# All rows of the V table are added by TensorE, none by VectorE, in a decoder layer with gathered experts

## The chip, the cores and the metric

One core of one Trainium2 chip runs the whole program. The metric is the device time of one execution in microseconds (us), median of three runs. The engines are named as in the profile: PE is TensorE, DVE is VectorE, ACT is ScalarE, POOL is GpSimd, SP is SyncE.

## The reference

One inference step of a one-layer decoder in float32 on 1024 prompt positions and 8 sample positions of width 1024. After a mixer (window attention and a convolution) comes the part in which the change lies, a product-key expert layer, and then a gated addition:

```python
def one(xc):
    q = (xc @ w_pq).reshape(PEER_CHUNK, PEER_HEADS, 2, D_HALF)
    s = jnp.einsum('nhpd,pkd->nhpk', q, sub_keys).astype(jnp.float32)
    s1, i1 = lax.top_k(s[:, :, 0], PEER_TOPK)
    s2, i2 = lax.top_k(s[:, :, 1], PEER_TOPK)
    ...
    top_s, pos = lax.top_k(cand, PEER_TOPK)
    eid = jnp.take_along_axis(cid, pos, axis=-1)
    g = jax.nn.softmax(top_s, axis=-1)
    act = jax.nn.gelu(jnp.einsum('nhkd,nd->nhk', u_tab[eid], xc).astype(jnp.float32), approximate=False)
    w = (g * act).astype(xc.dtype)
    return jnp.einsum('nhk,nhkd->nd', w, v_tab[eid])
...
x = x + peer(rmsnorm(x, norm_ffn), peer_wq, peer_sub_keys, peer_u, peer_v)
gate = jax.nn.sigmoid(rmsnorm(x, norm_ple) @ w_ple_gate)
return x + (p @ w_ple_proj) * gate
```

Each token has 8 heads with 16 experts, so 128 choices, each with one row of 1024 numbers of the table U and one of V (16384 rows each, 4 KB a row).

## The kernel before

The first 560 us or so are the mixer, which the change doesn't touch. `experts` then works on 8 tiles of 128 prompt tokens, t = 0 to 7, and on the 8 sample tokens. For each tile and each choice k it needs one gathered U row per token and one gathered V row per token: a gather fetches 128 rows of 4 KB into one slot of `rows` (128 partitions x 1024). Below, "a U row" and "a V row" mean such a slot, and V3 is that of k = 3.

A U row is used by `dot` (L1323): DVE multiplies it with the normed tokens, which lie in PSUM as `HP`, and sums. A V row is added with the weight w(t, k). There are two ways to do that. On PE (`add_row`, L1501) ACT first writes a diagonal matrix of the 128 weights (`diagonal`, L1128, four slots in `diag`), and two matmuls of 128x128 by 128x512 accumulate it times the row into `VA` in PSUM. On DVE (`add_row`, L1326) one `scalar_tensor_tensor` adds weight times row to `xf`, the residual of the tile in SBUF. `by_vector(t, k)` says which: DVE takes every fourth row of tiles 0 to 6 and every second of tile 7. `finish_x2` (L1337) adds `VA` and `xf`.

The order is written out by hand. Step s (0 to 6) adds the V rows of tile s and takes the dots of tile s + 1, one of each in turn: V row i, U row i of the next tile. In step 0 the U rows start 16 later. Step 7, the last, has only the V rows of tile 7, with eight U rows of the sample tokens before V36 and eight V rows of theirs before V60. POOL issues all gathers in this order (L1058). The slots form a ring of 11: gather number n waits until the row of gather n - 11 has been used, by the semaphore and count in `freed`, and POOL waits in order.

Beside the rows, fixed positions i (or j) of a step carry the ranking of tile s + 2, on PE `turn_h` at 36, `queries` at 42, 58, 74, 90 and `key_scores` four later; on DVE `choose_lists` at 54, 70, 86, 102 and `choose_pairs` at 58, 74, 90, 106. In step 0 the ranking of tile 1 comes first: DVE `choose(1, 0)` at i = 2 and `choose(1, 1)` at 6, then the lists and pairs of parts 2 and 3 at 24 to 44, PE its queries at 10 and 26. From step 1 on, the finish of tile s - 1 lies in i = 1 to 34: `finish_x2` at 1, `turn_p` at 4, `ple_product` at 8, `turn_h3` at 12, the two halves of `gate_product` at 18 and 24 on PE, `finish_norm` at 8, `finish_gain` at 15, `finish_sum` at 34 on DVE. In step 7 the same is done for the sample tokens at 60 to 96. Every engine works through its list in order, so what stands behind a block waits.

Of the kernel before, what the change touches and what calls it, by code (L numbers as in the profile page):

```python
# [6 lines left out]
ALU = mybir.AluOpType  # L7
# [7 lines left out]
NT = SEQ // P  # L15
# [20 lines left out]
CHOICES = PH * TOPK  # L36
# [5 lines left out]
DIAGS = 4  # L42
HEAD = 16
LAST = NT - 1
SAMPLE = NT
U_SAMPLE, V_SAMPLE = 36, 60


def by_vector(t, k):

    return k % 2 == 1 if t == LAST else k % 4 == 3


def v_turn(t, k):

    mine = by_vector(t, k)
    return sum(by_vector(t, i) == mine for i in range(k))


PE_ROWS = [sum(not by_vector(t, k) for k in range(CHOICES)) for t in range(NT)]  # L60
DVE_ROWS = [CHOICES - n for n in PE_ROWS]


def step_base(s):
# [12 lines left out]
def vrow_turn(t, k):  # L77
    if t == 0:
        return step_base(0) + (k if k < HEAD else HEAD + 2 * (k - HEAD))
    if t < LAST:  # L80
        return step_base(t) + 2 * k
    return step_base(t) + k + (NB if k >= U_SAMPLE else 0) + (NB if k >= V_SAMPLE else 0)
# [788 lines left out]
def experts(nc, ident, eps, norm_cols, arena, main_end, ahead_end, x1, p_prompt, p_sample, peer_u, peer_v,  # L871
# [5 lines left out]
    with ExitStack() as ctx:  # L877
        def sem(name):
            return ctx.enter_context(nc.semaphore(name))
# [13 lines left out]
        weights = take(2, CHOICES)  # L893
# [21 lines left out]
        rows = take(RING, D)  # L915
        xf = take(2, D)
# [20 lines left out]
        lists_read, chosen_ready = sem("lists_read"), sem("chosen_ready")  # L937
        gate_shifted, gexp_ready, gates_ready = sem("gate_shifted"), sem("gate_exp_ready"), sem("gates_ready")
        landed = [sem(f"rows_landed{i}") for i in range(RING)]
        u_used, vp_used, vd_used = sem("u_rows_used"), sem("v_rows_used_pe"), sem("v_rows_used_dve")  # L940
        gelu_ready, weights_ready, diag_ready = sem("gelu_ready"), sem("weights_ready"), sem("diag_ready")
        xf_landed = [sem(f"xf{i}_landed") for i in range(2)]
        p_landed, x2_ready, x2_rms, h3_ready = sem("p_landed"), sem("x2_ready"), sem("x2_rms"), sem("h3_ready")
# [15 lines left out]
        def slot(turn):  # L959
            return turn % RING  # L960

        def landing(turn):
            return landed[turn % RING], 16 * (turn // RING + 1)

        def pe_count(t, k):
            return sum(PE_ROWS[:t]) + v_turn(t, k)

        def dve_count(t, k):
            return sum(DVE_ROWS[:t]) + v_turn(t, k)

        freed = {}
        for t in range(NT):
            for k in range(CHOICES):
                freed[u_turn(t, k)] = (u_used, t * CHOICES + k + 1)
                freed[vrow_turn(t, k)] = (vd_used, dve_count(t, k) + 1) if by_vector(t, k) else (vp_used, pe_count(t, k) + 1)
        for n in range(NB):
            freed[sample_turn(0, n)] = (dots8_ready, n + 1)
            freed[sample_turn(1, n)] = (s_added, n + 1)
# [112 lines left out]
        def _(act):  # L1091
# [34 lines left out]
                nc.scalar.activation(gelu, dots[:, t % 2, :], ACT.Gelu).then_inc(gelu_ready, 1)  # L1126

            def diagonal(t, k):  # L1128
                n = pe_count(t, k)
                if n >= DIAGS:  # L1130
                    act.wait_ge(vp_used, n - DIAGS + 1)
                act.wait_ge(weights_ready, t + 1)
                nc.scalar.activation(diag[:, n % DIAGS, :], ident[:, :], ACT.Copy,  # L1133
                                     scale=weights[:, t % 2, k:k + 1]).then_inc(diag_ready, 1)
# [37 lines left out]
            for s in range(LAST):  # L1172
                f, q = s - 1, s + 2
                place_h(s + 1)
                gelu_of(s)
                for i in range(CHOICES + head(s)):
                    j = i - head(s)
                    if s == 0:
                        for p in range(2, PARTS):
                            if i == 16 * p - 21:  # L1180
                                take_queries(1, p)
                            if i == 16 * p - 18:
                                take_scores(1, p)
                        if i == 50:
                            exponentials(1)
                    else:
                        if i == 4:
                            x2_square(f, P)
                        if i == 6:
                            take_pT(f, P)  # L1190
                        if i == 10:
                            take_ple(f, P)
                        if i == 27:
                            gate_sigmoid(f, P)
                    if j == 14:
                        rank_norm(q, hT_flat)
                    if j == 38:
                        take_hT(q)
                    for p in range(PARTS):
                        if j == 43 + 16 * p:  # L1200
                            take_queries(q, p)
                        if j == 47 + 16 * p:
                            take_scores(q, p)
                    if j == 114:
                        exponentials(q)
                    if i < CHOICES and not by_vector(s, i):
                        diagonal(s, i)

            gelu_of(LAST)
            for i in range(CHOICES):  # L1210
                if i == 4:
                    x2_square(LAST - 1, P)
                if i == 6:
                    take_pT(LAST - 1, P)
                if i == 10:
                    take_ple(LAST - 1, P)
                if i == 27:
                    gate_sigmoid(LAST - 1, P)
                if i == 52:
                    act.wait_ge(dots8_ready, NB)  # L1220
                    nc.scalar.activation(gelu8, dots8, ACT.Gelu).then_inc(gelu_ready, 1)
                if i == 68:
                    x2_square(SAMPLE, NB)
                if i == 72:
                    take_pT(SAMPLE, NB)
                if i == 76:
                    take_ple(SAMPLE, NB)
                if i == 92:
                    gate_sigmoid(SAMPLE, NB)
                if i == 106:  # L1230
                    take_pT(LAST, P)
                if i == 110:
                    take_ple(LAST, P)
                if not by_vector(LAST, i):
                    diagonal(LAST, i)
            x2_square(LAST, P)
            gate_sigmoid(LAST, P)

# [3 lines left out]
        def _(dve):  # L1242
# [80 lines left out]
                nc.vector.tensor_tensor_reduce(out=row, in0=row, in1=HP[:, :], scale=1.0, scalar=0.0, op0=ALU.mult,  # L1323
                                               op1=ALU.add, accum_out=dots[:, t % 2, k:k + 1]).then_inc(u_used, 1)

            def add_row(t, k):  # L1326
                turn, n = vrow_turn(t, k), dve_count(t, k)
                dve.wait_ge(*landing(turn))
                if v_turn(t, k) == 0:
                    dve.wait_ge(weights_ready, t + 1)  # L1330
                    dve.wait_ge(xf_landed[t % 2], (t // 2 + 1) * 16)
                else:
                    dve.wait_ge(vd_used, n)
                nc.vector.scalar_tensor_tensor(out=xf[:, t % 2, :], in0=rows[:, slot(turn), :], scalar=weights[:, t % 2, k:k + 1],  # L1334
                                               in1=xf[:, t % 2, :], op0=ALU.mult, op1=ALU.add).then_inc(vd_used, 1)

            def finish_x2(f):  # L1337
                x = xf[:, f % 2, :]
                dve.wait_ge(vp_used, sum(PE_ROWS[:f + 1]))
                dve.wait_ge(vd_used, sum(DVE_ROWS[:f + 1]))  # L1340
                TT(x, VA[:, :], x, ALU.add).then_inc(x2_ready, 1)  # L1341

            def finish_norm(f, R):
# [32 lines left out]
            for s in range(LAST):  # L1376
                f, q = s - 1, s + 2
                for i in range(CHOICES + head(s)):
# [37 lines left out]
                        shift_gates(q)  # L1416
                    if j == 120:
                        normalise_gates(q)
                    if i < CHOICES and by_vector(s, i):
                        add_row(s, i)  # L1420
                    if j >= 0:
                        dot(s + 1, j)

            for i in range(CHOICES):
# [9 lines left out]
                if i == U_SAMPLE:  # L1434
                    dve.wait_ge(hbc_landed, NB * 16)
                    for n in range(NB):
                        turn = sample_turn(0, n)
# [3 lines left out]
                                                       op1=ALU.add, accum_out=dots8[:, n:n + 1]).then_inc(dots8_ready, 1)  # L1441
# [13 lines left out]
                    finish_gain(SAMPLE, NB)  # L1455
                if i == 96:
                    finish_sum(SAMPLE, NB)
                if by_vector(LAST, i):
                    add_row(LAST, i)
            finish_x2(LAST)  # L1460
            finish_norm(LAST, P)
            finish_gain(LAST, P)
# [3 lines left out]
        def _(pe):  # L1466
# [32 lines left out]
                last.then_inc(sc_ready, 1)  # L1499

            def add_row(t, k):  # L1501
                turn, n = vrow_turn(t, k), pe_count(t, k)
                pe.wait_ge(diag_ready, n + 1)
                pe.wait_ge(*landing(turn))
                for c in range(0, D, BANK):
                    last = nc.tensor.matmul(VA[:, c:c + BANK], diag[:, n % DIAGS, :], rows[:, slot(turn), c:c + BANK],  # L1506
                                            start=v_turn(t, k) == 0, stop=v_turn(t, k) == PE_ROWS[t] - 1)
                last.then_inc(vp_used, 1)

            def turn_p(f, R):  # L1510
                pe.wait_ge(p_landed, (order(f) + 1) * 16)
# [50 lines left out]
            for s in range(LAST):  # L1562
                f, q = s - 1, s + 2
                for i in range(CHOICES + head(s)):
# [24 lines left out]
                    for p in range(PARTS):  # L1589
                        if j == 42 + 16 * p:  # L1590
                            queries(q, p)
                        if j == 46 + 16 * p:
                            key_scores(q, p)
                    if i < CHOICES and not by_vector(s, i):
                        add_row(s, i)

            for i in range(CHOICES):
# [12 lines left out]
                if i == V_SAMPLE:  # L1610
                    pe.wait_ge(cols_ready, 1)
                    pe.wait_ge(fin_copied, LAST)
                    for n in range(NB):
                        turn = sample_turn(1, n)
                        pe.wait_ge(*landing(turn))
                        for c in range(0, D, BANK):
                            last = nc.tensor.matmul(QB[0:NB, c:c + BANK], w_cols[:, n, :], rows[:, slot(turn), c:c + BANK],  # L1617
                                                    start=(n == 0), stop=(n == NB - 1))
# [12 lines left out]
                    turn_p(LAST, P)  # L1631
                if i == 108:
                    ple_product(LAST, P)
                if not by_vector(LAST, i):
                    add_row(LAST, i)
            turn_h3(LAST, P)
            gate_product(LAST, P, 0)
            gate_product(LAST, P, BANK)
# [26 lines left out]
```

## Time and profile before

| | |
|---|---|
| median of 3 runs | 3579.75 us (3578.21 to 3581.89) |
| profiled execution | 3580.56 us |
| its span | 3578.8 us |
| PE busy, share of the span | 2555.1 us, 71% |
| DVE | 2642.1 us, 74% |
| ACT | 592.6 us, 17% |
| POOL | 2098.0 us, 59% |
| moved by gathers of POOL | 1082 MB in 2064 gathers |
| mean granted TensorE clock | 0.874 |

The page gives each engine's busy time over the whole span. Since the program has stages with different limits, the windows and timelines of single stretches say more. In them the count of a PE group is that of the trace, which has two entries for each float32 matmul of the program. "PEclk" is the granted share of the full TensorE clock, "DMA share" the mean busy share of the 16 DMA engines.

### The profile page before, as it was taken

The page shows a single profiled execution, that of the slowest core. Times are in us where ns is not written, and L with a number is a line of the kernel's source. Part 1 is how long each engine was busy: PE and PEld are TensorE (multiplying, and loading weights), DVE is VectorE, ACT ScalarE, POOL GpSimd, SP SyncE. Part 2 cuts the span into 40 slices and gives each one's busy share as a digit, 9 for nine tenths or more (in the row PEclk, how much of TensorE's full clock was granted, in tenths as well). Part 3 has the DMA queues.
Part 4 walks back from the last instruction along what each step waited for, and adds up shares of the span by engine and source line. Part 5 has one row for each costly group of instructions (what it writes and reads, how often), then busy time and mean ns, then how long its engine had stood idle before and what let it go on. Part 6 is the DMA issues. An engine that isn't in the chain of part 4 may idle for free. (4 is left out here: it accounts for less than half of the span.)

```text
span 3578.8 us, 27552 instructions
## 1 busy us (share of the span) xinstructions
PE 2555.1 (71%) x7750; PEld 1247.0 (35%) x7750; DVE 2642.1 (74%) x5894; ACT 592.6 (17%) x1337; POOL 2098.0 (59%) x2104
## 2 busy tenths in 40 slices
PE   6898985217776677677767776777777767776887
PEld 3554544204332233233323333333333333333322
DVE  4898975998788668766876688668866886687553
ACT  2333331001110211121112111111121112111111
POOL 1000002575767776777667777777777777776774
PEclk8999998558898898899988888899889889988999
DMA  5000035897999999999999999999999999999995
GB/s 190 24 29 23 30 114 206 325 382 292 382 357 360 396 394 356 363 404 394 357 351 391 395 361 363 399 394 360 359 396 403 357 365 405 391 359 380 372 409 206
DMA packets 318208, 1144.78 MB, mean 320 GB/s; under 512 B 37648, under 2 KB 41360, under 8 KB 317040
## 3 DMA queue, kind: packets, MB, share of 16 engines
q0 software_dynamic: 297216, 1082.26, 78.4%
q1 hardware_dynamic: 20856, 60.93, 4.8%
q8 instruction: 58, 0.95, 0.1%
q14 instruction: 78, 0.64, 0.1%
HBM read 1133.85 MB, written 10.72 MB: 320 GB/s over the span
## 5 line engine op out<-in xcount | busy, mean ns | idle before, releaser
L1506 PE MATMUL VA<-arena 128*128 128x512 f32 x2944 | 1609.8, 692 | 820.9 <-DMA arena<-in_peer_v_dram,arena 652.3
L1323 DVE CUSTOM_DVE_ANT_0 arena<-arena,HP 128x1024 f32<-128x1024 f32 x1024 | 1225.7, 1218 | 611.0 <-DMA arena<-in_peer_u_dram,arena 607.9
L1061 POOL DMA_INDIRECT arena<-in_peer_v_dram,arena x1032 | 1064.8, 1032 | 430.3 <-issue 253.1
L1061 POOL DMA_INDIRECT arena<-in_peer_u_dram,arena x1032 | 1011.7, 980 | 471.7 <-issue 259.3
L1506 PEld LDWEIGHTS VA<-arena 128*128 128x128 f32 x2944 | 603.5, 219 | 1763.1 <-issue 1369.9
L1133 ACT ACTIVATE arena<-ident,arena 128x128 f32<-128x128 f32 x736 | 274.8, 397 | 1259.6 <-PE VA L1506 1249.2
L1334 DVE SCALAR_TENSOR_TENSOR arena<-arena 128x1024 f32<-128x1024 f32 x288 | 369.8, 1284 | 116.1 <-DMA arena<-in_peer_v_dram,arena 110.4
L605 DVE SCALAR_TENSOR_TENSOR arena<-arena 128x128 f32<-128x128 f32 x960 | 273.4, 347 | 7.9
L395 POOL COPY arena<-arena 128x1024 f32<-128x1024 f32 x8 | 8.3, 1040 | 451.9 <-DVE arena L625 451.9
L1489 PEld LDWEIGHTS QB<-arena 128*128 128x128 f32 x2304 | 265.2, 194 | 21.4 <-issue 19.8
L1489 PE MATMUL QB<-arena 128*128 128x128 f32 x2304 | 266.0, 277 | 5.3 <-PEq L172 2.6
L717 PE MATMUL ZB<-arena 128*128 128x512 f32 (+3 forms) x576 | 225.5, 548 | 11.8 <-DVE arena L547 11.8
L717 PEld LDWEIGHTS ZB<-arena 128*128 128x128 f32 (+1 forms) x576 | 103.0, 182 | 125.0 <-issue 107.7
L758 PE MATMUL ZB<-arena 128*128 128x512 f32 (+1 forms) x288 | 137.3, 628 | 0.0
L1258 DVE FIND_INDEX8 arena<-arena 128x8 uint32<-128x128 f32 (+1 forms) x432 | 135.3, 329 | 0.0
L1255 DVE MAX8 arena<-arena 128x8 f32<-128x128 f32 (+1 forms) x432 | 116.9, 326 | 22.3 <-ACT arena L1112 18.6
L1543 PE MATMUL QB<-arena 128*128 128x512 f32 (+1 forms) x288 | 128.8, 601 | 1.3 <-DVE arena L1350 1.3
L1105 ACT ACTIVATE arena<-QB 128x512 f32<-128x512 f32 x36 | 21.5, 596 | 542.2 <-PE QB L1489 542.2
L704 PE MATMUL TB<-ident,arena 128*128 128x128 f32 (+5 forms) x270 | 45.6, 318 | 65.8 <-DVE arena L586 24.8
L1323 DVE DVE_READ_ACCUMULATOR2_ANT arena<- 128x1 f32 x1024 | 83.6, 82 | 0.0
L1543 PEld LDWEIGHTS QB<-arena 128*128 128x128 f32 (+1 forms) x288 | 52.2, 182 | 75.1 <-issue 73.3
L758 PEld LDWEIGHTS ZB<-arena 128*128 128x128 f32 (+1 forms) x288 | 53.2, 193 | 68.9 <-issue 68.9
(185 smaller groups left out, 1299.5 us busy)
## 6 DMA issues: line engine op xcount, KB each, us to landing
arena<-in_peer_u_dram,arena POOLq DMA_INDIRECT x1032, 6.6
arena<-in_peer_v_dram,arena POOLq DMA_INDIRECT x1032, 6.7
arena<-x SPq DMA_DIRECT2D x17, 512.0 KB, 6.7
arena<-in_x_prompt_dram SPq DMA_DIRECT2D x16, 512.0 KB
arena<-in_peer_wq_dram SPq DMA_DIRECT2D x8, 1024.0 KB, 14.2
arena<-in_w_in_dram SPq DMA_DIRECT2D x8, 896.0 KB, 12.9
x<-arena SPq DMA_DIRECT2D x8, 512.0 KB
arena<-in_w_ple_gate_dram SPq DMA_DIRECT2D x1, 4096.0 KB, 17.3
```

The costliest lines, as they stand in the source:

```text
L605: last = nc.vector.scalar_tensor_tensor(out=acc[:, c, :], in0=src, scalar=w, in1=acc[:, c, :], op0=ALU.mult, op1=ALU.add)
L717: return nc.tensor.matmul(ZB[0:R, cols], hT[:, k, 0:R], win_w[:, k, cols], start=(k == 0), stop=(k == KD - 1))
L758: last = nc.tensor.matmul(ZB[0:R, (first_bank + c) * BANK:(first_bank + c + 1) * BANK], mixedT[:, k, 0:R], wout_w[:, k, c * BANK:(c + 1) * ...
L1061: nc.gpsimd.indirect_dma_start(rows[:, slot(turn), :], None, table, bass.IndirectOffsetOnAxis(ap=index, axis=0)).then_inc(landed[slot(turn ...
L1133: nc.scalar.activation(diag[:, n % DIAGS, :], ident[:, :], ACT.Copy, scale=weights[:, t % 2, k:k + 1]).then_inc(diag_ready, 1)
L1255: last = nc.vector.max(out[:, m, part8], values[:, m, :])
L1258: last = nc.vector.max_index(out_i[:, m, part8], out[:, m, part8], values[:, m, :])
L1323: nc.vector.tensor_tensor_reduce(out=row, in0=row, in1=HP[:, :], scale=1.0, scalar=0.0, op0=ALU.mult, op1=ALU.add, accum_out=dots[:, t % 2 ...
L1334: nc.vector.scalar_tensor_tensor(out=xf[:, t % 2, :], in0=rows[:, slot(turn), :], scalar=weights[:, t % 2, k:k + 1], in1=xf[:, t % 2, :], ...
L1489: last = nc.tensor.matmul(QB[:, bank + a * P:bank + (a + 1) * P], wq[k][:, m * P:(m + 1) * P], hT[:, k, :], start=(k == 0), stop=(k == KD ...
L1506: last = nc.tensor.matmul(VA[:, c:c + BANK], diag[:, n % DIAGS, :], rows[:, slot(turn), c:c + BANK], start=v_turn(t, k) == 0, stop=v_turn( ...
L1543: last = nc.tensor.matmul(QB[0:R, c:c + BANK], h3T[:, k, 0:R], w_gate[:, k, c:c + BANK], start=(k == 0), stop=(k == KD - 1))
```

## The change

`by_vector` and the counts that follow from it go. Every V row gets its diagonal from ACT and its two matmuls from PE. DVE's `add_row` is gone. One semaphore `v_rows_used` with the count t x 128 + k + 1 frees the slots of all V rows. The wait for the residual `xf` moves from DVE's first add of a tile to `finish_x2`. The order of the gathers, the ring, the four diagonal slots and the ranking stay as they are.

```diff
-def by_vector(t, k):
-
-    return k % 2 == 1 if t == LAST else k % 4 == 3
...
-PE_ROWS = [sum(not by_vector(t, k) for k in range(CHOICES)) for t in range(NT)]
-DVE_ROWS = [CHOICES - n for n in PE_ROWS]
...
+        def v_count(t, k):
+            return t * CHOICES + k
...
-                freed[vrow_turn(t, k)] = (vd_used, dve_count(t, k) + 1) if by_vector(t, k) else (vp_used, pe_count(t, k) + 1)
+                freed[vrow_turn(t, k)] = (v_used, v_count(t, k) + 1)
...
             def diagonal(t, k):
-                n = pe_count(t, k)
+                n = v_count(t, k)
                 if n >= DIAGS:
-                    act.wait_ge(vp_used, n - DIAGS + 1)
+                    act.wait_ge(v_used, n - DIAGS + 1)
...
-                    if i < CHOICES and not by_vector(s, i):
+                    if i < CHOICES:
                         diagonal(s, i)
...
-            def add_row(t, k):
-                turn, n = vrow_turn(t, k), dve_count(t, k)
-                dve.wait_ge(*landing(turn))
...
-                nc.vector.scalar_tensor_tensor(out=xf[:, t % 2, :], in0=rows[:, slot(turn), :], scalar=weights[:, t % 2, k:k + 1],
-                                               in1=xf[:, t % 2, :], op0=ALU.mult, op1=ALU.add).then_inc(vd_used, 1)
-
             def finish_x2(f):
                 x = xf[:, f % 2, :]
-                dve.wait_ge(vp_used, sum(PE_ROWS[:f + 1]))
-                dve.wait_ge(vd_used, sum(DVE_ROWS[:f + 1]))
+                dve.wait_ge(v_used, (f + 1) * CHOICES)
+                dve.wait_ge(xf_landed[f % 2], (f // 2 + 1) * 16)
                 TT(x, VA[:, :], x, ALU.add).then_inc(x2_ready, 1)
...
-                    if i < CHOICES and by_vector(s, i):
-                        add_row(s, i)
...
             def add_row(t, k):
-                turn, n = vrow_turn(t, k), pe_count(t, k)
+                turn, n = vrow_turn(t, k), v_count(t, k)
                 pe.wait_ge(diag_ready, n + 1)
                 pe.wait_ge(*landing(turn))
                 for c in range(0, D, BANK):
                     last = nc.tensor.matmul(VA[:, c:c + BANK], diag[:, n % DIAGS, :], rows[:, slot(turn), c:c + BANK],
-                                            start=v_turn(t, k) == 0, stop=v_turn(t, k) == PE_ROWS[t] - 1)
-                last.then_inc(vp_used, 1)
+                                            start=k == 0, stop=k == CHOICES - 1)
+                last.then_inc(v_used, 1)
```

Where the instructions stand. First DVE in step 4, between `choose_lists` (its last instruction is the CAST) and `choose_pairs` (which begins with the TENSOR_TENSOR of 128x512) of the second part; "ISA arena<-arena,HP" is a dot. Before:

```order
2437 L1274 CAST arena<-arena 128x64
2438 L1323 ISA arena<-arena,HP 128x1024
2439 L1323 ISA arena 128x1
2440 L1334 SCALAR_TENSOR_TENSOR arena<-arena 128x1024
2441 L1323 ISA arena<-arena,HP 128x1024
...
2445 L1323 ISA arena<-arena,HP 128x1024
2446 L1323 ISA arena 128x1
2447 L1281 TENSOR_TENSOR arena<-arena 128x512
```

With the change, at the same place (the lines are numbered anew):

```order
2239 L1255 CAST arena<-arena 128x64
2240 L1304 ISA arena<-arena,HP 128x1024
...
2244 L1304 ISA arena<-arena,HP 128x1024
2245 L1304 ISA arena 128x1
2246 L1304 ISA arena<-arena,HP 128x1024
2247 L1304 ISA arena 128x1
2248 L1262 TENSOR_TENSOR arena<-arena 128x512
```

The four dots stay, and the one add among them is gone. Second, PE in the last step, from `turn_p` of tile 6 to the sample rows (an entry of VA is a matmul of the program, two to a V row). Before:

```order
295 L1468 MATMUL QB<-ident,arena 128x128 x2
296 L1506 MATMUL VA<-arena 128x512 x4
297 L1526 MATMUL QB<-arena 128x512 x4
298 L1506 MATMUL VA<-arena 128x512 x4
299 L1468 MATMUL TP<-ident,arena 128x128 x8
300 L1506 MATMUL VA<-arena 128x512 x6
301 L1543 MATMUL QB<-arena 128x512 x8
302 L1506 MATMUL VA<-arena 128x512 x6
303 L1543 MATMUL QB<-arena 128x512 x8
304 L1506 MATMUL VA<-arena 128x512 x36
305 L1617 MATMUL QB<-arena 8x512 x16
```

With the change:

```order
295 L1434 MATMUL QB<-ident,arena 128x128 x2
296 L1472 MATMUL VA<-arena 128x512 x8
297 L1492 MATMUL QB<-arena 128x512 x4
298 L1472 MATMUL VA<-arena 128x512 x8
299 L1434 MATMUL TP<-ident,arena 128x128 x8
300 L1472 MATMUL VA<-arena 128x512 x12
301 L1509 MATMUL QB<-arena 128x512 x8
302 L1472 MATMUL VA<-arena 128x512 x12
303 L1509 MATMUL QB<-arena 128x512 x8
304 L1472 MATMUL VA<-arena 128x512 x72
305 L1583 MATMUL QB<-arena 8x512 x16
```

The other work keeps its place, with twice as many V rows between its pieces. In the steps before, where PE had 3 of 4 rows, a piece of 18 such matmuls becomes one of 24.

## Rows read from the trace of the kernel before

**Rows 1.** Windows: A:B, length, busy PE PEld DVE ACT POOL, PEclk, DMA share, GB/s

```profile
820.00:3343.00 2523.00, 1805.59 (x5105) 845.72 (x5104) 1868.21 (x3958) 357.32 (x834) 1798.22 (x1781) 0.88 0.97 376
3343.00:3547.60 204.60, 175.69 (x398) 65.67 (x398) 100.56 (x94) 37.86 (x83) 141.37 (x138) 0.95 0.95 365
```

**Rows 2.** Windows of step 4: a quiet stretch, then a group with ranking

```profile
2330.00:2350.00 20.00, 13.64 (x30) 4.92 (x29) 13.21 (x20) 2.41 (x6) 15.13 (x16) 1.00 1.02 410
2406.00:2452.30 46.30, 34.62 (x123) 18.04 (x121) 38.89 (x98) 5.35 (x14) 32.92 (x32) 0.92 0.95 360
```

**Rows 3.** Timeline, PE, quiet stretch: start, us, what, count [idle before <-releaser]

```profile
2335.59 1.95 PE L1506 MATMUL VA<-arena 128*128 128x512 f32 x4 [0.60 <-DMA arena<-in_peer_v_dram,arena]
2338.15 1.95 PE L1506 MATMUL VA<-arena 128*128 128x512 f32 x4 [0.61 <-DMA arena<-in_peer_v_dram,arena]
```

**Rows 4.** Timeline, DVE: first, second and fourth start of `choose_lists` in step 4

```profile
2405.83 0.87 DVE L1255 MAX8 arena<-arena 128x8 f32<-128x128 f32 x4
...
2452.27 0.87 DVE L1255 MAX8 arena<-arena 128x8 f32<-128x128 f32 x4
...
2544.78 0.87 DVE L1255 MAX8 arena<-arena 128x8 f32<-128x128 f32 x4
```

**Rows 5.** Line 1061, POOL, 800 to 3579: V gather ns min/median/max, landing

```profile
L1061 POOL DMA_INDIRECT arena<-in_peer_v_dram,arena x1021: 932/937/2127, 799.7 to 3539.9; - x171
...
DMA to landing us min/median/max: 4.2/6.6/12.5
```

**Rows 6.** Timeline, DVE: around the second `choose_pairs` of step 4

```profile
2462.52 1.21 DVE L1323 CUSTOM_DVE_ANT_0 arena<-arena,HP 128x1024 f32<-128x1024 f32 x1
...
2463.66 0.68 DVE L1281 TENSOR_TENSOR arena<-arena 128x512 f32<-128x512 f32 x1
...
2474.10 1.21 DVE L1323 CUSTOM_DVE_ANT_0 arena<-arena,HP 128x1024 f32<-128x1024 f32 x1
...
2475.24 1.28 DVE L1334 SCALAR_TENSOR_TENSOR arena<-arena 128x1024 f32<-128x1024 f32 x1
```

**Rows 7.** Page, groups: DVE's adds of V rows

```profile
L1334 DVE SCALAR_TENSOR_TENSOR arena<-arena 128x1024 f32<-128x1024 f32 x288 | 369.8, 1284 | 116.1 <-DMA arena<-in_peer_v_dram,arena 110.4
```

**Rows 8.** Timeline, POOL: two gathers just after that `choose_pairs`

```profile
2475.59 1.74 POOL L1061 DMA_INDIRECT arena<-in_peer_v_dram,arena  x1 [2.28 <-DVE arena L1323]
...
2481.36 1.73 POOL L1061 DMA_INDIRECT arena<-in_peer_v_dram,arena  x1 [0.30 <-DVE arena L1323]
```

**Rows 9.** Timeline, start of step 0: PE and POOL

```profile
795.79 15.66 PE L1506 MATMUL VA<-arena 128*128 128x512 f32 x32 [75.80 <-ACT arena L1133]
...
812.74 0.94 POOL L1061 DMA_INDIRECT arena<-in_peer_v_dram,arena  x1 [8.66 <-DVE arena L1334]
...
829.89 1.94 POOL L1061 DMA_INDIRECT arena<-in_peer_v_dram,arena  x1 [12.49 <-DVE arena L1334]
...
842.23 0.94 POOL L1061 DMA_INDIRECT arena<-in_peer_u_dram,arena  x1 [0.30 <-issue]
```

**Rows 10.** PE in the last step: timeline, then groups of 3342.5 to 3547.5

```profile
3343.00 6.61 PE L1506 MATMUL VA<-arena 128*128 128x512 f32 x8 [5.10 <-ACT arena L1133]
...
3384.88 10.46 PE L1506 MATMUL VA<-arena 128*128 128x512 f32 x24
...
L1543 PE MATMUL QB<-arena 128*128 128x512 f32 (+1 forms) x64 | 28.1, 592 | 0.0
L1617 PE MATMUL QB<-arena 128*8 128x512 f32 x32 | 13.9, 592 | 0.6 <-DMA arena<-in_peer_v_dram,arena 0.6
L1526 PE MATMUL QB<-arena 128*128 128x512 f32 (+1 forms) x24 | 10.8, 592 | 0.0
```

**Rows 11.** Timeline, PE in step 4: the first gate half

```profile
2306.36 7.03 PE L1543 MATMUL QB<-arena 128*128 128x512 f32 x16
```

**Rows 12.** Timeline, PE in step 4: two V rows after an idle gap, then queries

```profile
2457.78 5.37 PE L1506 MATMUL VA<-arena 128*128 128x512 f32 x8 [3.18 <-DMA arena<-in_peer_v_dram,arena]
2462.99 7.31 PE L1489 MATMUL QB<-arena 128*128 128x128 f32 x64
```

More of the change, by code:

```diff
@@ L46 @@
 U_SAMPLE, V_SAMPLE = 36, 60
-def by_vector(t, k):
-    return k % 2 == 1 if t == LAST else k % 4 == 3
-def v_turn(t, k):
-    mine = by_vector(t, k)
-    return sum(by_vector(t, i) == mine for i in range(k))
-PE_ROWS = [sum(not by_vector(t, k) for k in range(CHOICES)) for t in range(NT)]
-DVE_ROWS = [CHOICES - n for n in PE_ROWS]
 def step_base(s):
@@ L939, in experts @@
         landed = [sem(f"rows_landed{i}") for i in range(RING)]
-        u_used, vp_used, vd_used = sem("u_rows_used"), sem("v_rows_used_pe"), sem("v_rows_used_dve")
+        u_used, v_used = sem("u_rows_used"), sem("v_rows_used")
         gelu_ready, weights_ready, diag_ready = sem("gelu_ready"), sem("weights_ready"), sem("diag_ready")
@@ L963, in landing @@
             return landed[turn % RING], 16 * (turn // RING + 1)
[L965 to L969, printed above, removed]
+        def v_count(t, k):
+            return t * CHOICES + k
         freed = {}
@@ L1233, in _ @@
                     take_ple(LAST, P)
-                if not by_vector(LAST, i):
-                    diagonal(LAST, i)
+                diagonal(LAST, i)
             x2_square(LAST, P)
@@ L1324, in dot @@
                                                op1=ALU.add, accum_out=dots[:, t % 2, k:k + 1]).then_inc(u_used, 1)
-            def add_row(t, k):
-                turn, n = vrow_turn(t, k), dve_count(t, k)
-                dve.wait_ge(*landing(turn))
[L1329 to L1333, printed above, removed]
-                nc.vector.scalar_tensor_tensor(out=xf[:, t % 2, :], in0=rows[:, slot(turn), :], scalar=weights[:, t % 2, k:k + 1],
-                                               in1=xf[:, t % 2, :], op0=ALU.mult, op1=ALU.add).then_inc(vd_used, 1)
             def finish_x2(f):
                 x = xf[:, f % 2, :]
-                dve.wait_ge(vp_used, sum(PE_ROWS[:f + 1]))
-                dve.wait_ge(vd_used, sum(DVE_ROWS[:f + 1]))
+                dve.wait_ge(v_used, (f + 1) * CHOICES)
+                dve.wait_ge(xf_landed[f % 2], (f // 2 + 1) * 16)
                 TT(x, VA[:, :], x, ALU.add).then_inc(x2_ready, 1)
@@ L1457, in _ @@
                     finish_sum(SAMPLE, NB)
-                if by_vector(LAST, i):
-                    add_row(LAST, i)
             finish_x2(LAST)
@@ L1593, in _ @@
                             key_scores(q, p)
-                    if i < CHOICES and not by_vector(s, i):
+                    if i < CHOICES:
                         add_row(s, i)
@@ L1633, in _ @@
                     ple_product(LAST, P)
-                if not by_vector(LAST, i):
-                    add_row(LAST, i)
+                add_row(LAST, i)
             turn_h3(LAST, P)
```

## The prediction

> **What bounds the kernel now.** I read the windows first, then the groups of instructions, the timelines of four engines around one ranking block, and last the PE rows of the last step. The expert part has three regimes.
>
> From 820 to 3343 us the 16 DMA engines are busy 0.97 of the time and move 376 GB/s [rows 1]. In a quiet stretch of a step they move 410 GB/s, in one with ranking 360 [rows 2]. A gathered row is 128 x 4 KB = 524,288 bytes, so 410 GB/s is one row in 1.28 us and one pair (a V row and a U row) in 2.56 us; PE's V rows start 2.56 us apart there and each waits for its DMA [rows 3]. DMA is the floor of a step, and what the other engines do costs time only where it leaves DMA without work. All such holes together are 2523 x (1 - 376/410) = about 209 us, which bounds any gain there.
>
> The holes lie at DVE's ranking blocks. In step 4 the first `choose_lists` starts at 2405.83 and the fourth at 2544.78: 46.3 us for each 16 pairs, where DMA alone needs 16 x 2.56 = 41.0 [rows 4]. So a group of 16 pairs loses 5.3 us. There are 28 in the steps of s=0 to 6, and the two late parts of tile 1 in step 0 make 30.
>
> Why, by the ring of 11 slots: a gather can land 4.2 us after its issue when nothing is queued, 6.6 at the median [rows 5], and its slot is wanted 11 x 1.28 = 14.1 us after the issue. A slot held longer than 14.1 - 4.2 = 9.9 us after its landing leaves DMA idle for the excess. `choose_pairs` runs from 2463.66 to 2474.10 [rows 6], 10.4 us. Without a lag it would start 1.2 us after the U row before it had landed, which is 1.4 us before the next U row lands; that one is free after 10.4 - 1.4 + 1.2 = 10.2 us. The block alone makes a hole of 0.3 us.
>
> In the last step only V rows come. DVE and PE share them, and the step takes 204.6 us at 365 GB/s, with PE busy 175.7 us [rows 1].
>
> **What goes from DVE: 32 adds in each of seven steps, 64 in the last, 288 of 1284 ns [rows 7].** In the last step DVE has room before and after, so this is worth nothing there. In the others it acts twice.
>
> *Lag.* From `choose_lists` at 2452.27 to `choose_pairs` at 2463.66 DVE works without a pause [rows 4, 6]: 11.4 us for the lists, four dots and one add. Four pairs land in 4 x 2.56 = 10.2 us, so it ends 1.15 us late. The add is 1.2 to 1.3 us of that [rows 6]; without it the lag of 1.15 us goes, and `choose_pairs` waits for its row.
>
> *Held gathers.* After the block the dot of 2474.10 frees a slot, POOL starts a gather at 2475.59, within the add of 2475.24, and that gather takes 1.74 us, ending 0.8 after the add [rows 6, 8]. The next such one takes 1.73 [rows 8]. The median is 0.94 [rows 5]. With DMA's queue empty just then, these two times 0.8 us are idle DMA: 1.6 us a group. Elsewhere the queue of 6.6 - 4.2 = 2.4 us covers them, so I count nothing.
>
> For this the Trainium skill, SBUF — State Buffer, section "Who interferes with whom", has a rule against the change: it infers that a two-input tensor op takes only the read interface shared with GpSimd, that making descriptors needs the write interface, and that such an op so does not stall a DMA. By that rule the 1.6 us would not come back. The trace does not agree, with its gathers of 1.74 and 1.73 us; the rule's case is the first rival.
>
> Per group 1.15 + 1.6 = 2.75 us, times 30 = 82.5 us. The ends: only the lag, 1.15; or all but the block's own 0.3 and some 0.4 for the loads of SP, 4.6.
>
> *Start of step 0.* DVE's V3 and V7 stand behind `choose` of tile 1, and POOL waits for them, 8.7 and 12.5 us [rows 9]. On PE, eight rows take 15.5 us from 795.8 to the queries at 811.3 [rows 9], the first 3.4 and the others 1.72. Ten rows, V0 to V9, then end at 814.7, the queries hold PE 7.15 us [rows 12], and V10 is free at 823.6. Going on by 1.72 a row, with 0.9 for the key scores, V16 ends at 834.9 and frees the slot of U5, whose gather starts at 842.2 now [rows 9]. That is 7.3 us; DMA's queue is then also less full in the new order, by up to 2 more. I take 9.
>
> **What comes to PE and ACT.** A V row is two matmuls, which the trace shows as four, and back to back 24 take 10.46 us: 1.72 us a row [rows 10]. ACT makes its diagonal in 0.4 us beside, four slots ahead, at no cost while PE takes 1.72.
>
> *Steps 0 to 6:* 32 x 1.72 = 55 us more each, in PE's idle time: 2.56 us come per pair, 1.72 are used. The tight places are the blocks. Queries (7.15 us, [rows 12]) hold the V row behind them 1.72 + 7.15 + 1.72 - 2.56 = 8.0 us after its landing, under 9.9. After V17 both gate halves (6.87 us each, [rows 11]) with six V rows between, four before, end V24 at 27.5 us after V17 landed; V24 lands after 17.9, so it is held 9.6, now 6.2. That is just covered; a slip costs 0.5 a step, 3 in six steps. Against it stands a gain: the V row that DVE took leaves PE idle 3.2 us, and the two rows after it take 5.37 us, not 3.6, at the lower granted clock [rows 12]. With every V row on PE the gap is gone. I take 1 us a step off the hole at the first queries, 6 in all.
>
> *Last step:* here the cover is gone. All 128 rows are PE's: 219.9 us. Its other work of that stretch stays: 28.1 + 13.9 + 10.8 for gates, sample rows and PLE [rows 10] and some 2 for transposes, 55 us. The first two rows at the lower clock take 6.61 instead of 3.43 us [rows 10]: 3.2. At V36 eight sample rows have the ring, so V36 is issued when V33 is done: 1.5 us of idle. Together 279.5 us, back to back, from 3343.0, where now 204.6 go: **+75**. The tail from `finish_x2` on is the same. ACT's and DVE's own steps there end rows ahead of PE's.
>
> **The sum** against the profiled execution, 3580.6 us (0.8 above the median of 3579.75): -82.5 - 9 - 6 + 3 + 75 = -19.5, so 3561, and from the median **3560 us**. Break-even is 2.1 us a group.
>
> **Rivals.**
>
> 1. *Held gathers cost nothing (slower).* Only the lag comes back: 30 x 1.15 + 9 + 6 - 3 = 46.5, against 75: **3608**. It decides below 2.1 us a group. For it: of 5.3 us my causes explain 0.3 + 2.75, so I know the hole only in part, and another wait may take its place, as that of POOL for PE's row behind the queries at the same turn. Against it: 1.74 and 1.73 us just where the queue is empty. The rule of the Trainium skill above comes to this time too. 0.15.
> 2. *PE becomes late in the steady steps (slower or the same).* If V24 and the first rows at the lower clock hold slots 5 us too long in each of six steps, 30 us of the gain go: **3590**. For it: 9.6 against 9.9, and PE idled 5.1 us before the last step and started low [rows 10]. Against: PE then catches up 0.8 us a pair. 0.08.
> 3. *Near balance.* The group gains 2.1 +- 0.25: **3580**. 0.17.
> 4. *The holes nearly close.* Groups gain 4.6: 30 x 4.6 + 12 = 150, **3505**. For it: an empty queue may itself slow the restart. Against: the 10.4 us block stays. 0.08.
>
> That the rows do not move at all is excluded by the order of the instructions. The forecast has 0.52.
>
> **Numbers.** Faster by over 0.2% (which is about what a measurement tells from no change, 7 us) is the forecast and rival 4: 0.60. Within: 0.17. Slower: rivals 1 and 2: 0.23. The range for 8 in 10 runs from a gain of 3.8 us a group, 3530, to one of 1.5, 3598.
>
> **What would show it.** Right: no L1334 on DVE; the start of one `choose_lists` to the next 43.5 us, not 46.3; no gather over 1.5 us just after a ranking block; the stretch of 820 to the last weights near 389 GB/s and some 85 us shorter; the last step some 280 us with PE busy almost all of it, at 1.72 us a row. Wrong: groups of 45 us or more (rival 1); POOL waiting for PE more than now at V18 to V24 (rival 2); a last step under 260 us, or one in which PE waits for ACT's diagonals.

## The result, and the profile after

The changed kernel takes 3575.41 us at the median of 11 runs, the kernel before 3582.6 us of 11: a ratio of 0.997, interval 0.9959 to 0.9982. By the ratio that is 10.7 us less, 6 to 15 by the interval; the two medians differ by 7.2 us. The forecast was 3560 us from a median of 3579.75, so 0.55% less; measured are 0.30% by the ratio and 0.20% by the medians. The direction was right and the time lies in the range, but the forecast gain was about two to three times the measured one. Ratios leave out slow executions, of which there was one, of last_quarter below: 5921 us.

The profiled execution took 3575.58 us (span 3573.9). The windows of the changed kernel that answer to [rows 1], in the same columns; the last weights are now ready at 3260.2 us, not 3342.1:

```profile
820.00:3261.00 2441.00, 2019.75 (x6030) 935.25 (x6028) 1596.07 (x3736) 446.67 (x1059) 1685.50 (x1780) 0.98 1.00 388
3261.10:3542.00 280.90, 278.08 (x653) 114.92 (x654) 19.55 (x29) 64.03 (x147) 129.87 (x135) 0.99 0.75 264
```

Steps 0 to 6 came to an end 82 us earlier, at 388 GB/s, not 376. The last step went from 204.6 to 281 us; PE is busy in 278 of them, and DMA is idle a quarter of the time. The granted TensorE clock of steps 0 to 6 rose from 0.88 to 0.98 of full speed, and PE's idle gaps of over 3 us went from 127 to 7 in the same stretch.

The time between two starts of `choose_pairs` is the measure of a ranking group. The DVE timeline of the changed kernel in step 4 (DVE's ranking is L1262 here), and the POOL timeline just after the second block, which ends at 2412.9, answer to [rows 6, 8]:

```profile
2358.55 0.69 DVE L1262 TENSOR_TENSOR arena<-arena 128x512 f32<-128x512 f32 x1
2402.41 0.69 DVE L1262 TENSOR_TENSOR arena<-arena 128x512 f32<-128x512 f32 x1
```

```profile
2411.18 0.94 POOL L1043 DMA_INDIRECT arena<-in_peer_u_dram,arena  x1 [2.29 <-PE VA L1472]
2414.36 0.94 POOL L1043 DMA_INDIRECT arena<-in_peer_v_dram,arena  x1 [2.24 <-DVE arena L1304]
2415.60 0.94 POOL L1043 DMA_INDIRECT arena<-in_peer_u_dram,arena  x1 [0.30 <-issue]
```

A group takes 43.9 us there. The starts of `choose_pairs` in the timeline give three intervals of 16 pairs in each of steps 0 to 6. Without the last of step 6, which takes 51.9 us before and 51.7 after, the mean of these 20 fell from 46.50 to 44.13 us. Group times below are this mean. The interval from the second to the third block of tile 1 (48.86 and 40.91 us) is not among them: it is 22 turns of step 0, and holds part of what its start gains. The expectations below speak of 46.55 and 44.0 us, which count it in.

Within 9 us behind the 30 blocks, the kernel before has 58 gathers of over 1.5 us and the changed one none. But POOL still waits, 2.3 us for PE's row behind the queries of the same turn and 2.2 us for the U row behind the block. The groups of the page on POOL and DVE:

```profile
L1304 DVE CUSTOM_DVE_ANT_0 arena<-arena,HP 128x1024 f32<-128x1024 f32 x1024 | 1223.5, 1220 | 821.7 <-DMA arena<-in_peer_u_dram,arena 819.3
...
L1043 POOL DMA_INDIRECT arena<-in_peer_v_dram,arena x1032 | 980.5, 950 | 487.0 <-issue 238.9
```

The mean V gather takes 950 ns on POOL; before it was 1032. The start of step 0, PE and POOL (to [rows 9]):

```profile
797.44 19.12 PE L1472 MATMUL VA<-arena 128*128 128x512 f32 x40 [75.73 <-ACT arena L1115]
816.40 7.31 PE L1455 MATMUL QB<-arena 128*128 128x128 f32 x64
```

```profile
825.70 0.94 POOL L1043 DMA_INDIRECT arena<-in_peer_u_dram,arena  x1 [7.86 <-PE VA L1472]
...
836.89 0.94 POOL L1043 DMA_INDIRECT arena<-in_peer_u_dram,arena  x1 [0.78 <-PE VA L1472]
```

The queries now hold the ring for 7.9 us, near what was reckoned, and U5 is issued at 836.9, 39.5 us after PE's first row. Before it was 46.4. Last PE in the last step, timeline and groups (to [rows 10]):

```profile
3261.05 8.80 PE L1472 MATMUL VA<-arena 128*128 128x512 f32 x16 [2.44 <-ACT arena L1115]
...
3322.28 20.76 PE L1472 MATMUL VA<-arena 128*128 128x512 f32 x48
3345.87 43.13 PE L1472 MATMUL VA<-arena 128*128 128x512 f32 x96 [2.82 <-DMA arena<-in_peer_v_dram,arena]
```

```profile
L1472 PE MATMUL VA<-arena 128*128 128x512 f32 x511 | 225.9, 601 | 5.3 <-DMA arena<-in_peer_v_dram,arena 2.8 <-ACT arena L1115 2.4
L1509 PE MATMUL QB<-arena 128*128 128x512 f32 (+1 forms) x64 | 28.1, 592 | 0.0
```

The x48 are 12 V rows in 20.76 us to the next gap, 1.73 each. The one hole is V36, 2.8 us, and after it the clock is low again for some 9 us: 24 rows take 43.13 us, where 24 x 1.72 is 41.3. The windows there (columns as above, the clock third from the end):

```profile
3345.87:3355.00 9.13, 9.13 (x18) 3.96 (x19) 0.00 (x0) 1.49 (x4) 7.00 (x8) 0.81 0.93 313
3355.00:3389.00 34.00, 34.00 (x81) 14.83 (x80) 0.39 (x2) 9.12 (x22) 21.84 (x24) 1.00 0.99 388
```

### The profile page after: what moved, and what is told of

It reads as the page before. It is cut to its first block, busy times and chain, and to the rows that moved or that the text cites. A ratio compares the mean times of both kernels' runs of the same rounds, so it can differ in the third digit from the quotient of the medians.

```text
span 3573.9 us, 30144 instructions
## 1 busy us (share of the span) xinstructions
PE 2872.0 (80%) x8902; PEld 1383.8 (39%) x8902; DVE 2287.3 (64%) x5606; ACT 707.9 (20%) x1625; POOL 1977.4 (55%) x2104
## 3 DMA queue, kind: packets, MB, share of 16 engines
q8 instruction: 68, 1.11, 0.1%
## 4 chain that ended last, share of the span: by engine, by line
PE 30%; DMA 20%; POOL 15%; DVE 12%; issue 6%; ACT 0%; ACTq 0%; DVEq 0%; POOLq 0%
PE VA L1472 20%; POOL arena L1043 15%; DMA arena<-in_peer_v_dram,arena 13%; DMA arena<-in_peer_u_dram,arena 7%; DVE arena L1304 6%; PE QB L1455 6%; PE QB L1509 3%; DVE arena L1239 2%; DVE arena L1236 1%; DVE arena L1243 1%; DVE arena L1270 1%; DVE arena L1273 1%; DVE arena L1274 1%; PE QB L1583 0%; PE QB L1492 0%
## 5 line engine op out<-in xcount | busy, mean ns | idle before, releaser
L1472 PE MATMUL VA<-arena 128*128 128x512 f32 x4096 | 1927.3, 610 | 499.9 <-DMA arena<-in_peer_v_dram,arena 357.8
L1472 PEld LDWEIGHTS VA<-arena 128*128 128x128 f32 x4096 | 740.0, 192 | 1622.8 <-issue 967.8
L1043 POOL DMA_INDIRECT arena<-in_peer_u_dram,arena x1032 | 975.4, 945 | 518.1 <-issue 237.6
L1043 POOL DMA_INDIRECT arena<-in_peer_v_dram,arena x1032 | 980.5, 950 | 487.0 <-issue 238.9
L1115 ACT ACTIVATE arena<-ident,arena 128x128 f32<-128x128 f32 x1024 | 389.8, 398 | 1290.9 <-PE VA L1472 1279.4
L1434 PE MATMUL TP<-ident,arena 128*128 128x128 f32 (+1 forms) x136 | 19.1, 287 | 71.4 <-DVE arena L1229 66.3
```

Of the source, the lines that this page charges most:

```text
L1043: nc.gpsimd.indirect_dma_start(rows[:, slot(turn), :], None, table, bass.IndirectOffsetOnAxis(ap=index, axis=0)).then_inc(landed[slot(turn ...
```

## The experiments

All ratios are to the kernel before on the same chip. A difference of 0.001 is 3.6 us. The first two cut the change in two by one line of `by_vector`. `finish_x2` waits for `xf` in them, as in the change.

**last_split** keeps DVE's rows in the last step alone:

```diff
-    return k % 2 == 1 if t == LAST else k % 4 == 3
+    return t == LAST and k % 2 == 1
```

> PE adds every V row of tiles 0 to 6; in the last step DVE keeps every second row as before. If the gain of steps 0 to 6 (82 us between the two profiles) and the cost of the last step (77 us) are separate terms, this has the one without the other: 3582.6 - 82 = about 3500 us, with the last step at 205 us. If the last step were slow for another reason than PE's rows (say a full ring or ACT's diagonals), or if the gain came from the last step's side, it would stay near 3575 us.

Measured 3496.04 us, ratio 0.9757 (0.974 to 0.9773): 87 us less. From the last weights to the last `finish_x2` it takes 203.2 us. This beats both kernels.

**last_pe** is the other half:

```diff
+    return t < LAST and k % 4 == 3
```

> The other half alone: DVE keeps every fourth V row of tiles 0 to 6, PE adds all rows of the last. Separate terms give 3582.6 + 77 = about 3660 us, groups of 46.3 us between the starts of choose_lists, and a last step of 281 us. If the two halves were not additive (a gain in steps 0 to 6 that needs the last step's order), it would be over 10 us away from that.

Measured 3659.82 us, 1.0217 (1.02 to 1.0234): 78 us more. Groups of 46.41 us, last step 282.2. The two halves add up: -87 + 78 = -9, against -10.7 measured for the whole.

**extra_psum** and **extra_sbuf** ask what of a DVE add costs a group. PE adds every V row of steps 0 to 6, and DVE does an add of the same size at the same places that adds zero times another array to `xf` and so changes nothing (not in the first 19 rows of step 0):

```diff
+            def extra(t, k):
...
+                nc.vector.scalar_tensor_tensor(out=xf[:, t % 2, :], in0=HP[:, :], scalar=0.0, in1=xf[:, t % 2, :],
+                                               op0=ALU.mult, op1=ALU.add).then_inc(extra_done, 1)
...
+                    if extra_at(s, i):
+                        extra(s, i)
```

In extra_sbuf `in0` is `gain`, in SBUF.

> As last_split, and DVE does at the places of its former adds in steps 0 to 6 an add of the same size that changes nothing (xf = 0 x HP + xf), with one input in PSUM and one in SBUF. It takes DVE's time but frees no row. My theory of two parts (lag 1.15 us a group, gathers held by an op with two SBUF inputs 1.6 us): only the lag comes back, so a group is 43.7 + 1.15 = 44.9 us and the time some 3500 + 34 = 3534 us, with no gather above 1.5 us behind a ranking block. If DVE's time alone makes the hole: 46.3 us and 3580. If it is only the held gathers, or V rows that wait on DVE: 43.7 us and 3500.

> As extra_psum, but both inputs of the idle add are in SBUF (xf = 0 x gain + xf). Two parts: 46.3 us a group, 3500 + 82 = 3582 us, gathers of 1.7 us behind each ranking block, as before. If holding the gathers costs nothing (the rival by the rule of the Trainium skill): the same time as extra_psum, 3534 us.

Measured: extra_psum 3521.83 us, 0.9828 (0.9812 to 0.9844); extra_sbuf 3563.73 us, 0.9946 (0.9929 to 0.9962). DVE and POOL behind a block in extra_psum:

```profile
2434.99 1.22 DVE L1348 SCALAR_TENSOR_TENSOR arena<-HP,arena 128x1024 f32<-128x1024 f32 x1
```

```profile
2435.34 0.94 POOL L1061 DMA_INDIRECT arena<-in_peer_v_dram,arena  x1 [3.30 <-DVE arena L1323]
2436.58 0.94 POOL L1061 DMA_INDIRECT arena<-in_peer_u_dram,arena  x1 [0.30 <-issue]
```

and in extra_sbuf:

```profile
2460.97 1.22 DVE L1348 SCALAR_TENSOR_TENSOR arena<-arena 128x1024 f32<-128x1024 f32 x1
...
2466.68 1.22 DVE L1348 SCALAR_TENSOR_TENSOR arena<-arena 128x1024 f32<-128x1024 f32 x1
```

```profile
2461.33 1.68 POOL L1061 DMA_INDIRECT arena<-in_peer_v_dram,arena  x1 [2.27 <-DVE arena L1323]
...
2467.03 1.68 POOL L1061 DMA_INDIRECT arena<-in_peer_v_dram,arena  x1 [0.30 <-DVE arena L1323]
```

The adds take 1.22 us in both kernels, and the first V gathers shown start 0.35 us into one. With an input in PSUM the gather takes 0.94 us, with both in SBUF 1.68, ending 0.82 after the add. Groups are 44.03 us in last_split, 44.94 in extra_psum, 46.05 in extra_sbuf and 46.50 before. So of the 2.47 us a group that the adds cost, 0.91 are DVE's time, 1.11 the held gathers, and 0.45 what is left. That the rest is V rows that themselves wait in DVE's queue is likely, but no run isolates it. In the whole time: 25, 42 and 19 us (the last with the start of step 0, some 6 to 7). The rival that holding costs nothing falls.

**before_groups, in_groups, step0_start** ask where the adds cost. Each is last_split with some DVE rows back:

```diff
+    return k % 2 == 1 if t == LAST else t > 0 and k % 4 == 3 and k < 52
```

```diff
+    return k % 2 == 1 if t == LAST else k >= 55 and (k - 55) % 16 in (0, 4, 8) and t > 0
```

```diff
+    return k % 2 == 1 if t == LAST else t == 0 and k in (3, 7)
```

> last_split with DVE adding the V rows k = 3, 7, ... 51 of tiles 1 to 6 again, 78 adds that lie ahead of the first choose_lists of a step. By my account a gather held by an add costs nothing where DMA has a queue; only PE's idle gap ahead of the first queries comes back, 1 us a step: 3496 + 6 = 3502 us. If every held gather cost its 0.6 to 0.8 us wherever it lies: 3496 + 78 x 0.6 = 3543.

> last_split with DVE adding in tiles 1 to 6 only the rows next to the ranking blocks: 55, 59, 63 and the same 16, 32 and 48 later, 15 of the 32. If the whole cost of a group (46.55 - 44.0 = 2.5 us) sits in these rows: 24 groups x 2.5 = 60, 3556 us. If it is spread over all adds in proportion to their number, 15 of 32: 3496 + 0.47 x 70 = 3529.

> last_split with DVE adding only V3 and V7 of tile 0, which stand behind choose(1, 0) and choose(1, 1). The term for the start of step 0 alone: 8 to 9 us, 3504 us. If PE's own queries at i = 10 hold the ring as long as DVE did, nothing: 3496.

Measured: before_groups 3501.76 us, 0.9758 (0.9739 to 0.9778), by the ratios the same as last_split's 0.9757, with room for some 9 us either way. in_groups 3552.3 us, 0.9909 (0.9892 to 0.9925), 54 us over it. step0_start 3506.28 us, 0.9774 (0.9758 to 0.9791), 6 us over it by the ratios, though the intervals overlap; its step 0 is 370.0 us, that of last_split 363.5. The 90 adds of in_groups cost 0.6 us each on average; 18 of them (V119, V123, V127) stand behind the last block of a step and not beside one.

The traces say more of before_groups than its ratio. From the weights of step 1 to those of the last step it takes 2107.2 us, where the four kernels with the same steps (after, last_split, last_quarter, step0_start) take 2100.1 to 2101.3. Its loss lies at the first queries, which PE has at 42. From V42 to V58 (each put at the mean landing of the seven gathers around its own, mean of steps 1 to 6) the gathers take:

| V rows there | kernels | us |
|---|---|---|
| DVE adds every fourth | before, last_pe, before_groups, split_adds | 43.1 to 43.9 |
| PE adds all (in in_groups up to V54) | the other nine | 41.9 to 42.5 |

extra_psum and extra_sbuf are among the nine, with 41.9 and 42.2: adds that take DVE's time and hold gathers cost nothing there. What costs 1 to 2 us a step is that the V rows are DVE's and not PE's. It fits the prediction's account of PE's idle gap and lower clock before the queries, though no run changes these alone. So the adds and held gathers ahead of the groups are free, and the rows that PE lacks at the first queries are not.

**split_pairs** asks what the rest of a group's loss is. On last_split:

```diff
                         if j == 58 + 16 * p:
-                            choose_pairs(q, p)
+                            pick_pairs(q, p)
+                        if j == 63 + 16 * p:
+                            name_pairs(q, p)
```

> last_split with choose_pairs in two pieces: its top-k part stays at 58 + 16p, the naming of the keys moves to 63 + 16p, so DVE is away for about 5 us twice, not 10.4 once. Of the 3.0 us a group that are still lost over DMA's 41.0 my prediction could explain 0.3 to 0.7. If the long block is the whole of it after all: groups of 41.5 us or less, 28 x 2.5 = 70 us, about 3426. If it is PE's queries at the same turn or other transfers: groups stay near 43.9 and the time at 3496.

Measured 3439.3 us, 0.9599 (0.9582 to 0.9615), 57 us less than last_split. Its `choose_pairs` in step 4:

```profile
2373.30 0.69 DVE L1285 TENSOR_TENSOR arena<-arena 128x512 f32<-128x512 f32 x1
2415.21 0.69 DVE L1285 TENSOR_TENSOR arena<-arena 128x512 f32<-128x512 f32 x1
```

41.9 us for 16 pairs, and 42.10 in the mean. The long block was 1.93 of the 3.07 us that last_split still lost over DMA's 40.96.

**split_adds** is the kernel before with the same cut of `choose_pairs`.

> The kernel before, adds of DVE and all, with choose_pairs in the same two pieces as split_pairs. It asks whether the adds cost anything once the hole behind the block is small. If adds cost only where DMA has run dry: little over split_pairs, which took 0.9599 of the kernel before, so 0.963 to 0.967, or 3450 to 3465 us, groups of 42.5. If an add costs its share wherever it stands, the 83 us of steps 0 to 6 come on top of split_pairs: 0.983, 3523 us, groups of 44.7.

Measured 3498.74 us, 0.9773 (0.9757 to 0.979), 62 us over split_pairs; groups of 43.52. Neither guess held, and by the time the second is nearer: the adds cost 1.4 us a group even without the long block. The trace shows what may lie behind it. POOL behind the first piece (2460.90 to 2465.96) in step 4:

```profile
2461.16 1.24 POOL L1061 DMA_INDIRECT arena<-in_peer_u_dram,arena  x1 [0.30 <-issue]
...
2467.67 1.53 POOL L1061 DMA_INDIRECT arena<-in_peer_v_dram,arena  x1 [0.30 <-issue]
2470.03 0.94 POOL L1061 DMA_INDIRECT arena<-in_peer_u_dram,arena  x1 [0.83 <-PE VA L1518]
```

Gathers are still held next to the pieces, by the add of 2467.11. And DVE has hardly any slack in a group: lists 5.6, pairs 10.4, 16 dots of 1.14 and 4 adds of 1.2 make 39.0 us of the 41.0 that DMA takes. POOL has little slack either: one gather after another takes it 0.94 + 0.30 = 1.24 us, where DMA moves a row in 1.28, so a queue that has run dry fills up slowly. Which of these makes the 1.4 us was not tried apart.

**last_quarter** sizes the last step. On last_split DVE has every fourth row there, PE 96:

```diff
+    return t == LAST and k % 4 == 3
```

> last_split with DVE taking every fourth row of the last step, not every second: PE has 96 rows there. If the last step is PE's sum (1.72 us a row, 55 us of other work, 2 us at the lower clock), it takes 165 + 57 = 222 us where last_split takes 203 (bound by DMA) and the changed kernel 282: 3496 + 19 = 3515 us. If it went with the number of rows moved from DVE (79 us for 64): 32 rows give 40 us, 3536.

Measured 3525.44 us, 0.985 (0.9829 to 0.987): 33 us over last_split; the last step took 232.9. Between the two guesses, nearer the second. PE's groups from 3261 to 3493 us:

```profile
L1508 PE MATMUL VA<-arena 128*128 128x512 f32 x384 | 172.7, 608 | 9.2 <-DMA arena<-in_peer_v_dram,arena 6.8 <-ACT arena L1133 2.4
L1545 PE MATMUL QB<-arena 128*128 128x512 f32 (+1 forms) x64 | 28.1, 592 | 0.0
```

PE is busy 225.1 us of these 232, so it is the bound, as reckoned. What the sum of 222 lacked is 6.8 us of idle at V36, behind the sample rows, and some 4 us more, for V rows at a lower clock (0.91 from 3334 to 3369 us).

**split_balance** lets DVE take three of four rows in the last step where PE has the finish of tile 6 and of the sample rows, on split_pairs:

```diff
+    return t == LAST and (k % 4 != 1 if 5 <= k < 33 or 69 <= k < 97 else k % 2 == 1)
```

> split_pairs with DVE taking three of four rows of the last step at k = 5 to 32 and 69 to 96, where PE has the finish of tile 6 and of the sample rows. DMA alone needs 144 x 1.28 = 184 us for the step, which takes 201 to 203. If PE's lag at these places makes the rest (6 and 7 us of late landings there): up to 12 us less than split_pairs, 0.957. If it is the waits of the sample rows themselves: no change, 0.960.

Measured 3435.23 us, 0.9599 (0.958 to 0.9618), the same ratio as split_pairs. The last step is 196.8 us, not 200.7: a third of the 12, and no difference in the whole time that the runs can tell. The fastest kernels of the study are thus split_pairs and this one, 4% under the kernel before.

## Why the prediction was right in direction and too large in size

*DMA as the floor, PE as the bound of the last step:* right. last_split and last_pe show both halves alone, and they add.

*Last step, +75 us:* measured 77 between the two traces (205.4 to 282.5 from the weights to `finish_x2`) and 78 by last_pe. The V36 idle was put at 1.5 us and is 2.8, and the clock dips after it.

*Groups, -82.5 us as 30 x 2.75:* this is the step that failed. A group gains 2.37 us, 46.50 to 44.13, so 30 gain 71, some 11 us too little, and the forecast stood only 19.5 us from no change. Both parts were in place and both too large. The lag was put at 1.15 and costs 0.91. The held gathers were put at 1.6, two of 0.8 with DMA idle for all of it; two are held behind nearly every block, but together they cost 1.11, so DMA can't have been idle for all of each hold. A third part of some 0.45 was not in the sum. (From last_split to the kernel before the three make 2.47; last_split's groups are 0.1 us shorter than those of the changed kernel.) Outside the groups held gathers are free to within 0.3 us a step, as the prediction had it (extra_sbuf against extra_psum from V42 to V58).

*PE's idle gap at the first queries, -6 us:* it came, at about its size. From V42 to V58 the gathers take 43.9 us before and 42.0 after, and before_groups takes 43.7 where last_split takes 42.4: 1.3 us a step, some 8 us in six steps. Its whole loss in steps 1 to 6 is 7 us.

*V24, +3 us:* the trace leans to it. POOL waits for the rows V18 to V33 4.7 us a step, where it waited 1.8, which is the sign of rival 2. From V18 to V42 the gathers take 67.1 us, not 66.7: 0.4 a step, and 0.5 was reckoned. No run isolates it, and before_groups, with 67.2, does not fit.

*Start of step 0, -9 us:* 7.0 in the issue of U5, 6 in the run. The slot arithmetic (7.3) was right, the 2 us added for a shorter queue were not.

*The sum:* the gains of steps 0 to 6 were put at 82.5 + 9 + 6 - 3 = 94.5 us and are 84 (from first to last weights, 2547.1 to 2463.5 us) to 87 (last_split). The terms as measured come to about that: 71 + 7 + 8 - 2 = 84. The cost was put at 75 and is 77 to 78. Each side is off by about a tenth or less, yet the difference of 19.5 shrinks to 7 to 11, since it is a small rest of two large terms. That the time still fell in the range owes something to its width, 3530 to 3598. Of the rivals the third, near balance, came closest: its group gain of 2.1 +- 0.25 ends where the measured one lies, and 3575.4 is nearer to its 3580 than to 3560. It had 0.17.

*Half-right beneath it:* the hole arithmetic. It let the block alone cost 0.3 us and had 2.2 of 5.3 us unexplained. split_pairs shows that the block made 1.9 at least. The 9.9 us rested on the shortest landing of all gathers, 4.2. Behind the blocks of the changed kernel the fastest takes 4.4 at the median, which makes up 0.2 us and no more. What the last 1.1 us a group are is open. POOL waits there for PE's row behind the queries of the same turn (2.29 us in the row above), and moving these queries was not tried.

## What to carry to other kernels

When a change moves work between engines, split its effect by the stage's bound before adding up: here one line of the kernel splits it into two changes, one that gains 2.4% and one that loses 2.2%, which as a whole looked like almost nothing. In a stage that DMA bounds through a ring of buffers, an instruction costs mainly beside the long blocks of its engine: here 0.6 us for an add of 1.2 us there, and nothing from V42 to V58. A run that adds the instruction without its effect prices it: rows of the trace alone gave 1.6 us for the held gathers of a group, the two runs 1.11. Where a forecast is the difference of two large terms, its uncertainty is theirs, and a tenth of each is the whole answer.

## What the hardware showed

POOL's gather is held by a DVE instruction with two inputs in SBUF and not by one of the same length with one in PSUM: 1.68 against 0.94 us, and 42 us in the whole time. The Trainium skill, SBUF — State Buffer, section "Who interferes with whom", says that a DVE instruction with two SBUF inputs contends with a GpSimd instruction that reads SBUF. These runs agree, if the gather reads its row numbers from SBUF. The same section infers that such an op does not stall the making of a DMA's descriptors. Here POOL's gather, as a whole, is held and ends 0.8 us after the add, and the measurement decides. Whether it waits for the reading of the numbers, which would leave that inference standing, or for the writing of descriptors, no run here tells apart.

The dot of this kernel, with `HP` in PSUM, doesn't hold gathers: after the change the mean gather is 945 to 950 ns beside 1024 dots. In these kernels, where an operand of DVE lies decides whether POOL's gathers run free.
